# Hybrid decoder block: the inversion masks moved behind the remainders of the transposed input, and the bias transfers moved ahead of the second weight's prefetch

### What is the reference?

```python
h = rms_norm(x, norm_mix_g)
x = x + hybrid_mixer(h, w_in, ..., w_branch_a, w_branch_b, w_out)
h = rms_norm(x, norm_ffn_g)
logits = h @ router_w + router_b              # 256 x 32
top_vals, top_idx = lax.top_k(logits, 4)      # gates = softmax(top_vals)
# for each expert e, on the tokens that chose it:
hid = t[tok] @ w1[e] + b1[e]                  # 1024 -> 2048
out = clamped_swiglu(hid) @ w2[e] + b2[e]     # 1024 -> 1024
return rms_norm(x + moe, norm_final_g)
```

### What does the change do?

It has three parts. The parameter tile `par` takes its bank from the rotation of banks 0 to 3, so that the four hT tiles get banks 4, 5, 6 and 7 (before: 4, 5, 7 and 4, with par in 6), and the banks of all later tiles move by one in their rotations. The five levels of `bits_apart` are computed after the eight hT_lo and no longer before them. The eight bias transfers are asked for ahead of slabs 4 to 7, the first expert's second weight (4 MB), and no longer behind them.

```diff
-    order.extend([("hT", 0), ("hT", 1), ("par",), ("hT", 2), ("hT", 3)])
+    order.extend([("hT", 0), ("hT", 1)])
+    z(("par",))
+    order.extend([("hT", 2), ("hT", 3)])
...
+                if (kind, it) == ("wo", 3):
+
+                    b1v = expert_b1[0].rearrange("e (b h c) -> h e b c", b=2, h=2)
+                    b2v = expert_b2[0].rearrange("e (h c) -> h e c", h=2)
+                    for part in range(4):
+                        r = slice(E * part, E * part + E)
+                        sp.dma_start(b_raw[r, 0:2, :], b1v[part // 2]).then_inc(bias_in, 16)
+                        sp.dma_start(b_raw[r, 2, :], b2v[part // 2]).then_inc(bias_in, 16)
                 for slab in slabs_after.get(n, ()):
                     load_slab(0, slab)
...
-                if (kind, it) == ("wo", 3):
-
-                    b1v = expert_b1[0].rearrange("e (b h c) -> h e b c", b=2, h=2)
-                    b2v = expert_b2[0].rearrange("e (h c) -> h e c", h=2)
-                    for n in range(4):
-                        r = slice(E * n, E * n + E)
-                        sp.dma_start(b_raw[r, 0:2, :], b1v[n // 2]).then_inc(bias_in, 16)
-                        sp.dma_start(b_raw[r, 2, :], b2v[n // 2]).then_inc(bias_in, 16)
...
             drains(dve.tensor_copy(pcol[:, :], view(("par",), NROWS)), ("par",))
-            bits_apart(range(2, 7))
             for c in range(KD // 2):
                 name = ("hT", c)
                 await_filled(dve, name)
...
                         drains(ins, name)
+            bits_apart(range(2, 7))
```

### What does the profiler show before the change?

How to read it: one execution, slowest core, us unless ns; L and a number is a source line. 1 busy time by engine, 2 the same in 40 slices (tenths; PEclk the granted TensorE clock), 3 DMA queues, 4 the chain that set the end, 5 groups by cost and what they waited for, 6 DMA issues and landing times.

```text
span 1450.2 us, 24014 instructions
## 1 busy us (share of the span) xinstructions
PE 1306.8 (90%) x9849; PEld 721.0 (50%) x9849; DVE 534.1 (37%) x1060; ACT 350.3 (24%) x639; POOL 193.2 (13%) x169
## 2 busy tenths in 40 slices
PE   6988989999999899999888999879988899889886
PEld 5977878887799733333332333223332333333332
DVE  7657675755356512223221222122221222213223
ACT  3644646555254411001000100001000010001001
POOL 2783563712020100000000000000000000000000
PEclk9999999999999799999999999999999999999999
DMA  5532322222279789999999999999999999999994
GB/s 169 155 117 81 96 61 88 62 78 70 66 246 371 274 344 407 412 424 425 428 425 425 423 427 425 426 423 425 426 426 425 425 426 426 426 425 425 427 425 172
DMA packets 92281, 457.70 MB, mean 316 GB/s; under 512 B 7451, under 2 KB 57731, under 8 KB 59411
## 3 DMA queue, kind: packets, MB, share of 16 engines
q1 hardware_dynamic: 91984, 456.13, 78.1%
q10 hardware_dynamic: 195, 0.05, 0.0%
HBM read 455.12 MB, written 1.05 MB: 315 GB/s over the span
## 4 chain that ended last, share of the span: by engine, by line
PE 45%; DMA 42%; DVE 7%; issue 2%; POOL 2%; ACT 1%; SPq 1%; PEldq 0%; DVEq 0%; ACTq 0%
DMA w1s<-in_expert_w_dram 40%; PE pair L2285 15%; PE bank L1779 5%; PE pair L1779 5%; PE bank L2328 4%; POOL w_lo L710 2%; DVE mT L1392 1%; PE bank L2248 1%; DMA work<-in_expert_b_dram 1%; DVE u L1214 1%; DMA wring<-in_w_out_dram 1%; PE bank L2281 1%; PE pair L1777 1%; DVE u L1208 1%; PE pair L1927 1%
## 5 line engine op out<-in xcount | busy, mean ns | idle before, releaser
L2285 PE MATMUL pair<-w1s,xg 128*64 128x512 f32 x2048 | 479.8, 603 | 76.6 <-DMA w1s<-in_expert_w_dram 67.2
L2285 PEld LDWEIGHTS pair<-w1s,xg 128*64 128x64 f32 x2048 | 140.4, 137 | 354.2 <-issue 255.9
L2328 PE MATMUL bank<-w2s,actT 128*64 128x512 f32 x1024 | 226.8, 596 | 0.0
L1621 DVE TENSOR_SCALAR ehot<-headones,same 128x128 fp32r<-128x128 f32 x33 | 9.5, 287 | 392.3 <-PE pair L2285 392.2
L710 POOL TENSOR_TENSOR w_lo<-wring,w_hi 128x512 fp32r<-128x512 f32 (+1 forms) x96 | 130.4, 1389 | 94.8 <-ACT w_hi L773 94.7
L2328 PEld LDWEIGHTS bank<-w2s,actT 128*64 128x64 f32 x1024 | 70.8, 137 | 139.7 <-issue 139.7
L1074 ACT ACTIVATE work<-work 128x512 f32<-128x512 f32 x32 | 20.2, 632 | 452.4 <-DVE work L1642 452.4
L1667 DVE TENSOR_TENSOR xs<-xs,pair 128x512 f32<-128x512 f32 x126 | 80.7, 682 | 117.4 <-PE pair L2371 114.1
L1632 DVE SCALAR_TENSOR_TENSOR eo_lo<-bank,slot_gate,eo_hi 128x512 fp32r<-128x512 f32 x32 | 24.0, 751 | 188.5 <-ACT eo_hi L1083 188.5
L1083 ACT ACTIVATE eo_hi<-bank,slot_gate 128x512 fp32r<-128x512 f32 x32 | 22.0, 687 | 284.5 <-PE bank L2328 284.5
L1779 PE MATMUL bank<-hT_hi,w_lo 128*128 128x256 f32 x184 | 53.0, 288 | 4.6 <-POOL w_lo L710 4.6
(11 more groups left out here) (519 smaller groups left out, 2049.6 us busy)
## 6 DMA issues: line engine op xcount, KB each, us to landing
w1s<-in_expert_w_dram SPq DMA_DIRECT2D x128, 2048.0 KB, 25.0
w2s<-in_expert_w_dram SPq DMA_DIRECT2D x124, 1024.0 KB, 23.2
wring<-in_w_in_dram SPq DMA_DIRECT2D x29, 1024.0 KB, 5.3
wring<-in_w_in_dram SPq DMA_DIRECT2D x8, 512.0 KB, 4.6
wring<-in_w_branch_a_dram SPq DMA_DIRECT2D x4, 1024.0 KB, 8.1
wring<-in_w_branch_b_dram SPq DMA_DIRECT2D x4, 1024.0 KB, 6.2
wring<-in_w_out_dram SPq DMA_DIRECT2D x4, 1024.0 KB, 7.8
w2s<-in_expert_w_dram SPq DMA_DIRECT2D x2, 2048.0 KB, 9.8
```

What stands on the lines that cost most here:

```text
L2285: last = pe.matmul(banks[1 + j // 2][64 * (j % 2):64 * (j % 2) + 64, :], x[:, k, :], w1s[:, k, 512 * j:512 * j + 512], start=False, stop=( ...
L2328: last = pe.matmul(banks[5][64 * dh:64 * dh + 64, :], actT[:, 2 * q + b, 64 * half:64 * half + 64], w2[:, f, 512 * dh:512 * dh + 512], sta ...
```

### How long did it take before?

| | before |
|---|---|
| median time | 1454.64 us |
| profiled execution, its own time | 1452.61 us |
| its span | 1450.2 us |
| PE busy | 1306.8 us (90%) |
| DVE busy | 534.1 us (37%) |
| ACT busy | 350.3 us (24%) |
| POOL busy | 193.2 us (13%) |
| chain that ended last, w1s transfers | 40% |
| chain, bias transfer (work) | 12.22 us from 475.41 us |
| HBM read | 455.12 MB |
| granted TensorE clock, 480 to 490 us / 490 to 500 us / 500 to 510 us | 1.00 / 0.55 / 0.60 |

### What did the forecast say?

The prediction took the path to be touched only at the head and last projection, the rest shifting rigidly: 4.7 + 3.6 = 8.3 us off 1454.6 us gives 1446.3 us, range 1441.5 to 1450.5 us.

### Did it help?

The kernel now needs 0.98% less time.

The changed kernel takes 1440.09 us (median, 1439.87 to 1441.53) against 1454.66 us for the kernel before: 14.57 us less, ratio 0.9902 with a 95% interval of 0.9884 to 0.9919. The profiled execution of the changed kernel took 1439.95 us with a span of 1437.5 us, so the two traces differ by 12.7 us, and 1.9 us of the medians' difference isn't in them.

The account below looks back on a forecast made before the run.

Parts of the forecast that it names:

- The head: Before the first weight block's products: remainders end at roughly 18.8 us against 23.5 us once masks move, saving 4.7 us.
- a slow form: Head: remainders hT_lo run slowly while GpSimd splits until about 16.9 us, ending roughly 18.8 us; at 0.50 us each, 16.7 us.
- The fourth tile's own bank: Head: fourth transpose no longer shares the first's bank, so remainders start at about 12.7 us; part of the 4.7 us.
- way to the other side: Longer half clock around the first expert plus bank-rotation waits in four rounds: over 10 us, 1457 us; slower by over 0.2%: 0.02.
- The wait for the biases: Last projection: biases asked for some 2.4 us earlier, ahead of 4 MB; TensorE's 4.0 us wait shrinks, saving 3.6 us.
- the last addition to the residual xs: Last projection: about 0.5 us of TensorE's 4.0 us wait must stay for this addition.
- The clock: Around the first expert: a shorter pause leaves TensorE at half clock longer; named only as a loss, not in the sum.
- What follows the routing: Expert stage: shifts rigidly, as the w1s transfers that pace it start when the routing is done.
- The second weight: First expert's second weight: arrives later by 5 us, harmless because it isn't read before 531 us.

### Why the prediction had the direction right and the size too small

The main cause is two waits that lay on the path to the end, and the second took a stretch of half-clock work with it: in the two traces, 5.5 us at the head, 4.2 us of TensorE's wait for the biases, and 2.3 us of clock behind that wait. With the masks moved and the banks exchanged alone the kernel took 1448.63 us (5.4 us less than the 1454.04 us of the kernel before on that chip); with the bias transfers alone put ahead of the second weight it took 1447.28 us (6.8 us less). The forecast had 4.7 us and 3.6 us for them, 8.3 us in all, against 14.6 us measured.

**The head, forecast 4.7 us, measured 5.4 us in the medians: right mechanism, size a little small.** The head is what comes ahead of the first weight block's products. The forecast said that five levels of bit differences, from which masks are made, held VectorE for 7.55 us ahead of the remainders hT_lo of the transposed input, and that everything behind would shift rigidly. On the whole it did: the second weight block's transfer was asked for 5.3 us earlier, the output projection's first transfer, some 420 us later, 5.7 us earlier, and the third block's transposes of the residual started 5.5 us earlier (in between, a transfer asked for at 158 us came only 3.9 us earlier, and the one at 239 us 5.4 us again). The mis-sized step was the speed of the remainders while GpSimd splits a weight: the forecast took them in a slow form, with the last ending at about 18.8 us, but they ran at 0.51 us each and ended at 16.84 us. So the first product started 6.6 us earlier (17.09 in place of 23.72 us). What was given back is the clock: the 48 first products took 7.26 us in the changed kernel against 5.96 us, since more of them ran at the lower level (granted clock 0.50 from 18 to 20 us). The mask instructions have SBUF operands alone and took 1.2 us beside GpSimd and 0.2 us without it; the remainders read one operand from PSUM. The Trainium skill says in "SBUF — State Buffer", "SBUF: two separate sides", that VectorE and GpSimd share a pair of ports under an exclusive lock, which VectorE needs for an instruction with two SBUF inputs (against a GpSimd instruction that reads SBUF) or in a two-port mode. The trace agrees for the mask's subtraction, which has two SBUF inputs (1.22 us beside GpSimd, 0.22 us later), and for the remainders, which have one (0.51 us). The mask's shifts have one SBUF input and were as slow (1.15 to 1.22 us); whether they ran in a two-port mode no row shows.

**The fourth tile's own bank, forecast as a part of that saving: worth nothing measurable.** With the masks moved and the old banks kept, the kernel took 1439.85 us (ratio 0.9901) against 1440.09 us (0.9902) for the whole change. The 7.34 us for which ScalarE waited before the last hT_hi was the masks' wait seen from another engine; with the old bank and the masks moved it was 0.84 us. Nor did the rotated banks add waits in the four mixer rounds that the times could show, as the forecast's way to the other side had it.

**The wait for the biases, forecast 3.6 us, measured 4.2 us: right mechanism, slightly small.** ScalarE waited 7.1 us for the bias transfers, asked for behind 4 MB of a weight that isn't read for another 44 us; VectorE and then TensorE waited with it. Asked for first, a transfer landed in 4.7 us (median) in place of 12.4 us, and TensorE's 4.0 us wait went completely. The forecast kept 0.5 us of it for the last addition to the residual xs (which makes 3.5 us, not the 3.6 us that it summed); but TensorE has the third block's transposes and logits to do meanwhile, so the addition hides behind them.

**The clock, not in the sum, measured 2.2 to 2.3 us: the step that failed.** The forecast counted the wait as its own length and put the slow work behind it at nothing. Behind 4 us without work the granted clock stood at 0.50 (1.2 GHz), and from the last transposes of the residual to the position products the kernel needed 7.70 us. It needed 5.37 us where the wait was gone, in the changed kernel (granted clock 1.00) and with the bias order alone changed, and 7.71 us with the biases late and everything else changed. With the biases late but TensorE given unused matmuls during the wait it needed 5.50 us, and the whole kernel was 1.7 us faster (ratio 0.9987, interval 0.9977 to 0.9996) with no transfer moved. Of the 2.3 us, 0.5 us were filler matmuls that the kernel already had ahead of the position products: at half clock they ended after the mask for which those products wait. The forecast named the clock only as a way to lose time, with TensorE longer at half clock for a shorter pause; the opposite happened. The Trainium skill has the rule in "TensorE: Matmul & The Clock Gate", "Part 1: The HAM clock gate": the throttled state is the default and activity releases it. The runs agree: 0.50 behind the idle stretch, 1.00 where the unused matmuls filled it. Priced at 2.3 us, this term would have made the sum 10.6 us; the other misses are 1.4 us in the head and the wait, 0.6 us behind the position products, and some 2 us that stay open below.

**What follows the routing was rightly taken as rigid.** The first matmul with an expert weight came 12.6 us earlier (494.36 against 506.95 us), of which 0.6 us was gained from the position products on, where these and some gathers ran at full clock. The end came 12.7 us earlier. The second weight, asked for behind the biases, delayed nothing that shows: the stretch from that first matmul to the end took 943.2 us before and 943.1 us after.

**What stays open.** The two traces account for 12.7 us: 5.5 us at the head, 4.2 us of wait (the last transposes start 9.65 us earlier, those of the third block 5.46 us), 2.3 us of clock up to the position products, and 0.6 us behind them make 12.6 us. The medians differ by 14.6 us. The profiled execution of the kernel before took 1452.6 us, near the fast end of its runs (1452.2 to 1455.9 us), with a mean granted clock of 0.986 where the 14 later ones had 0.981 to 0.985. So a typical execution of it loses some 1.5 to 2 us more than its trace shows. Half clock at other places is one candidate: with the bias order alone changed, in a head identical to the old one, the 48 first products took 7.87 us in one execution against 5.96 us, and with the unused matmuls the profiled execution had the granted clock at 0.65 and 0.50 in two stretches from 84 to 92 us, where the kernel before had 1.00. That this is what makes the rest wasn't shown.

### What carries over to other kernels?

A wait of TensorE costs more than its length when the work behind it then runs at half clock: price the stretch behind it too, from the granted clock of its windows. Filler matmuls in the wait recover that part alone (here 1.7 us) and tell it apart from the wait. Small transfers that an engine will soon wait for go into the queue ahead of a bulk prefetch that is needed late, and mask-making goes behind the instructions that others wait for, above all where it is slowed beside GpSimd (here from 0.2 to 1.2 us an instruction) and those instructions are not.

### What did the runs show of the hardware?

GpSimd's eight splits took 5.80 us both beside VectorE's masks and beside its reads of PSUM. VectorE alone paid: mask instructions on 64 columns that otherwise take 0.20 us took 1.2 us each, up to 16.84 us, while the last of the splits is shown to end at 17.65 us. The clock also fell without a wait as long as the removed one: in the changed kernel TensorE was busy 1.93 us and 1.68 us of two stretches of 3 us, and the next stretch stood at 0.51. And the same code met the lower clock for different lengths from run to run: the first 48 products took 5.94, 5.96 and 7.87 us in three traces with the old head, and 6.06 us with the masks moved and the old banks kept against 7.26 us with the whole change.
